# Expert places sorted by number, the lower half of the rows read back during the last scatter, one weight block ahead

**Profiler page.** The page is one execution under the profiler, slowest core; times in us unless marked ns, Lnnn a source line. Parts: engine busy times, 40 slices in busy tenths (PEclk is TensorE's granted clock), DMA queues, the critical chain, the costliest instruction groups (busy, mean ns, idle before and its releaser), DMA issues.

```text
span 1107.8 us, 17642 instructions
## 1 busy us (share of the span) xinstructions
PE 1034.2 (93%) x6734; PEld 732.8 (66%) x6734; DVE 419.3 (38%) x1363; ACT 228.5 (21%) x714; POOL 253.2 (23%) x417
## 2 busy tenths in 40 slices
PE   6999999999999989879999899999998999998984
PEld 6877777885555545468768687687887555554542
DVE  1244454442333322242343433435455333432225
ACT  4234442110000000023232323322311000000002
POOL 3613332011222222123121221212211122221213
PEclk9999999999999999999999999999999999999998
DMA  9413041679999999986311312218067999999996
GB/s 311 135 43 115 1 190 46 264 266 358 418 419 416 418 420 420 399 309 198 119 59 31 114 31 96 68 69 333 25 259 250 402 418 419 418 415 420 418 414 264
DMA packets 73335, 282.15 MB, mean 255 GB/s; under 512 B 10410, under 2 KB 37114, under 8 KB 47200
## 3 DMA queue, kind: packets, MB, share of 16 engines
q1 hardware_dynamic: 58768, 249.31, 57.3%
q0 software_dynamic: 14480, 31.65, 8.2%
HBM read 268.66 MB, written 28.70 MB: 268 GB/s over the span
## 4 chain that ended last, share of the span: by engine, by line
PE 82%; DMA 11%; DVE 3%; issue 2%; ACT 1%; SPq 0%; POOL 0%; DVEq 0%; POOLq 0%; ACTq 0%
PE ps L1877 23%; PE ps L2184 17%; PE ps L1869 11%; PE ps L2196 9%; DMA area<-in_w_up 8%; PE ps L2169 3%; PE ps L2415 2%; PE ps L1849 2%; PE ps L2077 2%; PE ps L2191 2%; PE ps L2062 2%; PE ps L1940 1%; PE ps L2092 1%; DMA area<-y_scratch 1%; PE ps L2381 1%
## 5 line engine op out<-in xcount | busy, mean ns | idle before, releaser
L1877 PE MATMUL ps<-area 128*128 128x256 f32 x1152 | 265.6, 383 | 8.1 <-DVE area L1700 3.0
L2184 PE MATMUL ps<-area 128*64 128x256 f32 x976 | 226.6, 386 | 17.4 <-DMA area<-in_w_up 8.4
L1877 PEld LDWEIGHTS ps<-area 128*128 128x128 f32 x1152 | 213.9, 191 | 40.4 <-issue 5.5
L2185 PE MATMUL ps<-area 128*64 128x256 f32 x944 | 219.5, 386 | 0.0
L2184 PEld LDWEIGHTS ps<-area 128*64 128x64 f32 x976 | 130.3, 138 | 82.3 <-issue 18.9
L715 POOL DMA_INDIRECT y_scratch<-area,idx_i x64 | 63.8, 998 | 332.7 <-DVE area L1553 286.8
L1869 PE MATMUL ps<-area 128*128 128x272 f32 x512 | 123.5, 395 | 3.9 <-DVE area L1712 3.9
L2185 PEld LDWEIGHTS ps<-area 128*64 128x64 f32 x944 | 126.0, 138 | 0.0
L2196 PE MATMUL ps<-area 128*64 128x512 f32 x236 | 114.1, 606 | 4.8 <-issue 4.0
L1538 DVE SCALAR_TENSOR_TENSOR area<-ps,area 64x256 f32<-64x256 f32 x64 | 31.4, 490 | 220.4 <-ACT area L1024 220.4
L2197 PE MATMUL ps<-area 128*64 128x512 f32 x236 | 114.2, 606 | 0.0
(11 more groups left out here) (252 smaller groups left out, 1207.4 us busy)
## 6 DMA issues: line engine op xcount, KB each, us to landing
area<-in_w_gate SPq DMA_DIRECT2D x61, 1024.0 KB, 24.6
area<-in_w_up SPq DMA_DIRECT2D x59, 1024.0 KB, 21.5
area<-in_w_down SPq DMA_DIRECT2D x59, 1024.0 KB, 27.6
area<-in_w_b_qkv SPq DMA_DIRECT2D x12, 1024.0 KB, 8.6
area<-y_scratch SPq DMA_DIRECT2D x8, 1024.0 KB, 10.1
area<-in_w_a_qkv SPq DMA_DIRECT2D x6, 1024.0 KB, 13.1
hid<-in_w_down SPq DMA_DIRECT2D x6, 1024.0 KB, 21.7
hid<-in_w_up SPq DMA_DIRECT2D x6, 1024.0 KB, 28.1
```

Source lines behind the costliest of these rows:

```text
L1877: ins = nc.tensor.matmul(ps[:r, bank, at_col:at_col + F], x[:, k, COL[t]:COL[t] + r], w[:, k, :], start=k == k0, stop=k == k1 - 1)
L2184: nc.tensor.matmul(ps[0:CAP, bank, 0:F], x[:, k, :], wg[:, k, :], start=k == 0, stop=k == KD - 1)
L2185: ins = nc.tensor.matmul(ps[CAP:P, bank, 0:F], x[:, k, :], wu[:, k, :], start=k == 0, stop=k == KD - 1)
```

**Timings so far.**

| what | value |
|---|---|
| median of 3 runs | 1114.23 us (1111.59 to 1115.54) |
| profiled execution | 1109.56 us, span 1107.8 us |
| busy TensorE / VectorE / ScalarE / GpSimd | 1034.2 / 419.3 / 228.5 / 253.2 us |
| DMA | 282.15 MB, mean 255 GB/s |
| share of TensorE, DMA, VectorE in the chain that ended last | 82%, 11%, 3% |

**Computes.**

```python
def hier_moe(h, w_rg, b_rg, w_re, b_re, w_gate, w_up, w_down):
    ...
    g_hot = jax.nn.one_hot(g_idx, N_GROUPS, dtype=jnp.float32)
    el_sel = jnp.einsum('nge,ng->ne', el, g_hot)
    pe = jax.nn.softmax(el_sel, axis=-1)
    top_v, top_i = lax.top_k(pe, TOP_K_IN_GROUP)
    top_v = top_v / jnp.sum(top_v, axis=-1, keepdims=True)
    gate_e = jnp.sum(jax.nn.one_hot(top_i, EXPERTS_PER_GROUP, dtype=jnp.float32) * top_v[..., None], axis=1)
    gate = g_hot[:, :, None] * (g_prob[:, None] * gate_e)[:, None, :]
    y = jnp.zeros_like(x)
    for g in range(N_GROUPS):
        a = jnp.einsum('nd,edf->nef', x, w_gate[g])
        u = jnp.einsum('nd,edf->nef', x, w_up[g])
        hh = jax.nn.silu(a) * u * gate[:, g, :, None].astype(x.dtype)
        y = y + jnp.einsum('nef,efd->nd', hh, w_down[g])
    return y.reshape(b_, t, d)
...
        hp = hp + hier_moe(rms_norm(hp, norm_ffn[i]), ...)
```

**Patch.** The two experts of a row are now placed by number: place 0 holds the lower-numbered expert's result, place 1 the other's. The gates are sorted to match by gates_by_expert, run by VectorE during the second expert. Each read of a tile is split in two. Lower places (all five tiles in layer 1, two in layer 0) are read once all scatters but that of the last expert have landed; the last expert can only be a row's higher one. The other lower places and the higher places are read after the last scatter. VectorE's sum is split into add_lower and add_higher, TensorE's products likewise. The first weight block of layer 1 is loaded ahead of all these reads, the second among them. GpSimd makes the gate diagonals before the last but one scatter, not after all experts, and two idle products at the end are gone. A semaphore per tile counts the lower reads, and the count shares the weight slots' semaphores.

```diff
--- before.py
+++ after.py
@@ -213,13 +213,17 @@
 
 
 A_LOADS, MOE_LOADS, B_LOADS = weight_loads()
-WHERE, BEFORE = {}, {}
+WHERE, BEFORE, HALF_IN = {}, {}, []
 turns, owner = {}, {}
-for weight, slot_name in A_LOADS + MOE_LOADS[0] + B_LOADS + MOE_LOADS[1]:
-    turns[slot_name] = turns.get(slot_name, 0) + 1
-    WHERE[weight] = slot_name, 16 * turns[slot_name]
-    BEFORE[weight] = owner.get(slot_name)
-    owner[slot_name] = weight
+for layer, loads in enumerate((A_LOADS + MOE_LOADS[0], B_LOADS + MOE_LOADS[1])):
+    for weight, slot_name in loads:
+        turns[slot_name] = turns.get(slot_name, 0) + 1
+        WHERE[weight] = slot_name, 16 * turns[slot_name]
+        BEFORE[weight] = owner.get(slot_name)
+        owner[slot_name] = weight
+    for slot_name in ("N0", "N1", "W0", "X0", "X1"):
+        turns[slot_name] += 1
+    HALF_IN.append([(slot_name, 16 * turns[slot_name]) for slot_name in ("N0", "N1", "W0", "X0", "X1")])
 assert [MOE_SLOTS[layer][(LEFT_OUT + j) % NSLOT] for layer in range(2) for j in range(3)] == ["R4", "R5", "S0"] * 2
 
 
@@ -332,7 +336,8 @@
     yout = [part(M1 + 1792 + 512 * i, OUT_HALF) for i in range(2)] + [part(R_G, OUT_HALF)]
     assert M1 + 1792 + 2 * 512 <= slot_at["W0"] and slot_at["W0"] + SLOT <= M0
     ovw = part(R_R + 4 * SLOT, 3, SLOT)
-    y2b = [part(2 * D * i, 2, D) for i in range(3)] + [part(R_X + 2 * D * i, 2, D) for i in range(2)]
+    y2b = [[part(D * at, D) for at in pair] for pair in ((0, 1), (2, 3), (5, 4))] \
+        + [[part(R_X + D * at, D) for at in pair] for pair in ((0, 1), (2, 3))]
     assert 6 * D <= slot_at["M"] and 4 * D <= KD * N
 
 
@@ -419,6 +424,7 @@
         sem("r_mm"), sem("r_exp"), sem("r_hot"), sem("r_before"), sem("r_sel"), sem("r_slots"), sem("r_idx"))
     r_d, r_sum = sem("r_d"), sem("r_sum")
     r_clear = sem("r_clear")
+    half_in = [[(w_ready[name], value) for name, value in x] for x in HALF_IN]
     ones = cst[:, C_ONE:C_ONE + P]
     before = cst[:, C_BEFORE:C_BEFORE + P]
     slot_no = cst[:, C_SLOT:C_SLOT + CAP].unsqueeze(1).broadcast_to([P, 2, CAP])
@@ -543,6 +549,9 @@
                 sp.wait_ge(*last_use(BEFORE[key]))
             load(key)
 
+        def y_rows_of(t, c):
+            return y2_dram[4 * COL[t]:4 * COL[t] + 4 * ROWS[t], :].rearrange("(p c) d -> p (c d)", c=4)[:, D * c:D * c + D]
+
         def moe_loads(layer):
             s = ov[layer]
 
@@ -588,15 +597,32 @@
                 for i in SUM_PE:
                     sp.wait_ge(tile_in[TILES[4][i]], 64)
                 sp.sem_inc(prepared, 1)
-            for b in range(2):
-                sp.wait_ge(scat[b], NE // 2 * (layer + 1) * 16)
-            for i, t in enumerate(TILES[2 * layer + 2]):
-                r = ROWS[t]
-                sp.dma_start(y2b[t][:r, :, :],
-                             y2_dram[4 * COL[t]:4 * COL[t] + 4 * r, :].rearrange("(p c) d -> p (c d)", c=4)
-                             .rearrange("p (a b) -> p a b", b=D)).then_inc(tile_in[t], 16)
-                if layer == 0 and i < 2:
-                    load_after_owner(B_LOADS[i][0])
+
+            tiles = TILES[2 * layer + 2]
+
+            def rows_of_lower(i):
+                sp.dma_start(y2b[tiles[i]][0][:ROWS[tiles[i]], :], y_rows_of(tiles[i], 0)).then_inc(half_in[layer][i][0], 16)
+
+            def rows_of_higher(i):
+                sp.dma_start(y2b[tiles[i]][1][:ROWS[tiles[i]], :], y_rows_of(tiles[i], 1)).then_inc(tile_in[tiles[i]], 16)
+
+            for t in range(4):
+                sp.wait_ge(tile_in[t], 32 * (layer + 1))
+            if layer == 0:
+                load_after_owner(B_LOADS[0][0])
+            sp.wait_ge(gu_mm, NE * (layer + 1))
+            sp.wait_ge(scat[0], NE // 2 * (layer + 1) * 16)
+            sp.wait_ge(scat[1], (NE // 2 * (layer + 1) - 1) * 16)
+            early = NT if layer else 2
+            for i in range(early):
+                rows_of_lower(i)
+            sp.wait_ge(scat[1], NE // 2 * (layer + 1) * 16)
+            for i in range(NT):
+                rows_of_higher(i)
+                if i + 1 >= early and i + 1 < NT:
+                    rows_of_lower(i + 1)
+                if layer == 0 and i == 1:
+                    load_after_owner(B_LOADS[1][0])
 
         def rows_in(t):
             sp.dma_start(hid[:ROWS[t], t, :], I["x_prompt"][0, P * t:P * t + P] if t < 4 else I["x_sample"][0]) \
@@ -744,6 +770,13 @@
                     extra = pool.value_load(ov_i[0:1, layer:layer + 1], min_val=0, max_val=MAX_EXTRA)
                     with pool.If(extra > 0):
                         overfull_gather(0, xg_extra)
+                if layer and e == NE - 2:
+                    pool.wait_ge(d_mm, NE * layer + e)
+                    for i in SUM_PE:
+                        for c in range(2):
+                            ins = nc.gpsimd.tensor_scalar(gate_diag[i][c], ident, gw[:, c, TILES[4][i]:TILES[4][i] + 1],
+                                                          1.0, ALU.mult, ALU.mult)
+                    ins.then_inc(prepared, 1)
                 scatter(e)
                 if e == OV_AFTER:
                     with pool.If(extra > 0):
@@ -866,12 +899,6 @@
             norm_small(3, i)
         moe(1)
 
-        pool.wait_ge(ye_sb, 2 * NE)
-        for i in SUM_PE:
-            t = TILES[4][i]
-            for c in range(2):
-                ins = nc.gpsimd.tensor_scalar(gate_diag[i][c], ident, gw[:, c, t:t + 1], 1.0, ALU.mult, ALU.mult)
-        ins.then_inc(prepared, 1)
         for i in range(NT):
             norm_small(4, i)
         pool.wait_ge(y_out[0], 16 * 4)
@@ -1266,6 +1293,8 @@
             nc.vector.memset(lg, 0.0)
             nc.vector.memset(both, 0.0)
             nc.vector.memset(where, 0.0)
+            nc.vector.memset(first_of[:, :, 1, 0:2], 0)
+            nc.vector.memset(chosen, 0.0)
             nc.vector.memset(gtop, 0.0)
             nc.vector.memset(etop, 0.0).then_inc(r_clear, 1)
 
@@ -1388,7 +1417,9 @@
                     pen[:r, t, :].unsqueeze(2).broadcast_to([r, G, EPG]), ALU.add))
                 own(dve, nc.vector.max(etop[:r, t, :], em[:r, t, :]))
                 own(dve, nc.vector.max_index(first_of[:r, t, 1, :], etop[:r, t, :], em[:r, t, :]))
-                own(dve, nc.vector.tensor_copy(chosen[:r, t, 1:3], first_of[:r, t, 1, 0:2]))
+                nc.vector.tensor_tensor(chosen[:r, t, 1:2], first_of[:r, t, 1, 0:1], first_of[:r, t, 1, 1:2], ALU.min)
+                own(dve, nc.vector.tensor_tensor(chosen[:r, t, 2:3], first_of[:r, t, 1, 0:1], first_of[:r, t, 1, 1:2],
+                                                 ALU.max))
                 for c in range(2):
                     ins = nc.vector.tensor_scalar(hot[c][:r, t, :], iota_e[:r, :], chosen[:r, t, 1 + c:2 + c], None,
                                                   ALU.is_equal)
@@ -1517,8 +1548,26 @@
             own(dve, nc.vector.reciprocal(per_tile(9), per_tile(8)))
             own(dve, nc.vector.tensor_scalar(per_tile(10), per_tile(5), 1.0, None, ALU.add))
             own(dve, nc.vector.reciprocal(per_tile(11), per_tile(10)))
-            own(dve, nc.vector.tensor_tensor(gw[:, 0, 0:NT], per_tile(9), per_tile(11), ALU.mult))
-            own(dve, nc.vector.tensor_tensor(gw[:, 1, 0:NT], gw[:, 0, 0:NT], per_tile(5), ALU.mult))
+            own(dve, nc.vector.tensor_tensor(rs[:, 0, 0:NT], per_tile(9), per_tile(11), ALU.mult))
+            own(dve, nc.vector.tensor_tensor(rs[:, 1, 0:NT], rs[:, 0, 0:NT], per_tile(5), ALU.mult))
+
+            def gates_by_expert():
+                for k in range(2):
+                    ins = nc.vector.tensor_copy(rs[:, 2 + k, 0:NT], first_of[:, :, 1, k])
+                own(dve, ins)
+                for k in range(2):
+                    for c in range(2):
+                        ins = nc.vector.tensor_tensor(rs[:, (6, 8)[k] + c, 0:NT], chosen[:, :, 1 + c], rs[:, 2 + k, 0:NT],
+                                                      ALU.is_equal)
+                own(dve, ins)
+                for k in range(2):
+                    for c in range(2):
+                        ins = nc.vector.tensor_tensor(rs[:, (6, 8)[k] + c, 0:NT], rs[:, (6, 8)[k] + c, 0:NT], rs[:, k, 0:NT],
+                                                      ALU.mult)
+                own(dve, ins)
+                for c in range(2):
+                    ins = nc.vector.tensor_tensor(gw[:, c, 0:NT], rs[:, 6 + c, 0:NT], rs[:, 8 + c, 0:NT], ALU.add)
+                own(dve, ins)
 
             def x_copy(e):
 
@@ -1622,6 +1671,8 @@
 
             x_copy(0)
             for e in range(NE):
+                if e == 1:
+                    gates_by_expert()
                 if e == OV_AFTER + 1:
                     with dve.If(extra > 0):
                         overfull_x(0)
@@ -1665,13 +1716,19 @@
                     overfull_h(o)
                     overfull_y(o)
 
-        def combine(layer, t):
-
+        def add_lower(layer, t):
+            r = ROWS[t]
```

(43 more changed lines are left out.)

**After the run.** Run time went up by 0.54%.

| what | before | changed |
|---|---|---|
| median, same chip | 1111.92 us (7 runs) | 1117.24 us (7 runs, 1115.9 to 1120.77) |
| ratio to before | 1 | 1.0054, 95% interval 1.0035 to 1.0072 |
| profiled execution / span | 1109.56 / 1107.8 us | 1119.89 / 1118.1 us |

Of these, 4.5 us stand ahead of layer 0's last scatter, which is issued at 476.91 us instead of 472.37; in the trace of a kernel with the same code up to there (the first experiment) it is issued at 472.56. Stretches of the traces are therefore compared by their own length.

The account below looks back on a forecast made before the run. The prediction took the stretch from each layer's last scatter to the rows read back as what the change acts on. Gains of 0.5 us (layer 0) and 4 (end), less 0.3, made 4.2 us: about 1110.0 us, range 1106.0 to 1113.5.

Parts of the forecast that it names:

- the step on the end: End of layer 1: early lower halves bring the last landing 1 to 1.5 us forward; overlapping gains counted as 4 us.
- The step on layer 0: End of layer 0's experts: tile ready some 4 us sooner, at most 1.1 us comes through, 0.5 us counted.
- The cap: Layer 0: idle products of 5.38 and 2.42 us stay, ending at 482.7 against 483.81, so at most 1.1 us gained.
- The 3.9 us counted for three sums: End of layer 1: three of VectorE's six sums, 3.9 us, leave its crowded tail; part of the 4 us.
- half of TensorE's 3.71 us: End of layer 1: TensorE keeps half of 3.71 us; one of the overlapping gains counted together as 4 us.
- The step on gates and routing: Routing steps and second expert: one more small operation per routing step and a dozen for sorted gates cost 0.3 us.
- The way named for the other side: Both layers: early reads hold up the last scatter by 2 us or more, giving 1115 us; slower had chance 0.07.

Follow-up runs that it names:

- the first experiment: Changed kernel with only layer 1's first weight block put back behind the first higher read, early lower reads kept; 1114.92 us, ratio 1.0032 to the kernel before.

**Why the prediction was wrong.**

It forecast 1110.0 us, within 1106.0 to 1113.5, from a base of 1114.23 (three runs; seven gave 1111.92). The kernel took 1117.24 us, 0.54% more than before where 0.2 to 0.4% less was expected.

**Two parts of the change cost the time, in like measure: the weight block moved ahead, and the tiles read in halves.** Of the 6.0 us lost by the ratio, 2.4 went when the block was put back alone (1114.92 us), and 3.6 stayed, with the halves and the lesser parts of the change; the intervals of the two ratios overlap (1.0035 to 1.0072 and 1.0006 to 1.0058), so that split is rough.

The block, in layer 0: it is issued 1.24 us before the last scatter, and that scatter takes 6.84 us from issue to landing instead of 2.40. TensorE's idle products start only at that landing, so the first key product of the next layer comes 17.6 us after the scatter's issue instead of 13.8; in a second trace of the same layer-0 code it was 16.3. With the block put back alone the scatter took 2.41 us and that stretch 14.9 us, so about 1.4 to 2.7 us of it are the block's. Where the lower reads of layer 0 were late in both kernels, putting the block back took the scatter from 4.71 to 2.40 us, the stretch from 19.3 to 15.3 and the time from 1121.58 to 1116.54 us.

The halves: with neither the block nor an early read ahead of layer 0's last scatter the kernel still took 1116.54 us, 0.47% more than before, and in two kernels with all reads late, which differ in nothing but this, the reads of the end took 16.1 us in halves and 13.2 us whole. What they cost is told at the step on the end.

**The step on layer 0 failed in what it left out.** It said that the idle products let at most 1.1 us of an earlier tile come through and allowed about 0.6 us for a scatter held up by the early reads: a gain of 0.5 us. The cap was read rightly: in the changed kernel the products run 8.53 us without a break, where the forecast had 7.80, and the tile is there before they end. But the weight block was booked as a gain, and it was not asked when it would be issued nor what else was in the queues then: the block alone ahead cost the scatter 2.3 us (4.71 against 2.40). The early reads without the block did no harm to it (2.41 us), though they were issued 1.28 us after it there and 0.45 us after it in the changed kernel; behind the block they added 2.1 us (6.84 against 4.71).

**The step on the end failed in sign.** It forecast a last landing 1 to 1.5 us earlier, and 4 us in all. Counted from the issue of the last scatter, the last rows landed after 17.3 us instead of 16.0. The lower reads did start 2.3 us ahead of the higher ones, but from 1 to 5 us after the first issue half rows of 4 KB moved at 229 and then 203 GB/s, where whole rows of 8 KB moved at 266 and then 426, and they fell back once more later. From the first issue to the last landing the reads took 16.0 us instead of 13.0; in five other kernels with half rows it was 15.8 to 16.1 us, in the other one with whole rows 13.2. The same slow opening, 252 and 211 GB/s, was there with no scatter beside it. And as all lower halves went first, the first tile's second sum began 13.0 us after the scatter's issue instead of 7.5.

The 3.9 us counted for three sums taken out of VectorE's tail, and half of TensorE's 3.71 us, did not come through: the three sums ran in time that was idle anyhow, the rest of the tail stood closer together, later, and from the last landing to the last scaling it took 7.6 us instead of 7.3. From the last scatter's issue to the last scaling it took 24.9 us instead of 23.3, and 25.6 to 26.8 us in three other kernels with the same end. Reading the halves late there made it 27.1 us: the early start is worth 0.3 to 2.2 us by these traces, less than the halves cost. That half rows lengthen the reads is shown by the traces of the eight kernels (15.8 to 16.1 us in all six with half rows, 13.0 and 13.2 in the two with whole rows), and two of these kernels differ in nothing else. Between these two the stretch to the last scaling grew from 23.7 to 25.5 us; their times, 1112.76 and 1113.91 us, are too close to show it, so what the halves cost in the end is known only roughly.

**The step on gates and routing held, as far as the runs can tell.** Forecast at 0.3 us; alone, with the early diagonals, they gave a ratio of 1.0011, between 0.9996 and 1.0025, that is 1.2 us and not clear of nothing.

**The way named for the other side** was a last scatter held up by 2 us or more in both layers by early reads, to 1115 us. A held-up scatter it was, but in layer 0 alone, by the block in the first place, and by 4.4 us; layer 1's, with early reads beside it and no block, landed after 2.8 us, and after 2.9 before. At 0.07, the chance of slower was far too low for a change that puts three kinds of transfers beside the one that everything waits for.

**Open.** Why the scatter stood still is not settled. In the four microseconds after its issue its queue moved 1 packet and the other 1069, all 1024 pieces of the block among them; the scatter's 79 others followed. The Trainium skill ("DMA: Bandwidth & Descriptors", section "Queues, rings and completion order") says that each transfer engine takes turns between queues, a whole packet at a time, of some 9 to 17 descriptors and at most 64. An estimate from these figures: the block's 1024 pieces, spread evenly over 16 engines, are 64 for each, so turns of 9 to 17 would have let the scatter in after about a quarter of the block, and only turns at the ceiling hold it up for all of it. The trace shows it held up until the block was through, but no run here changes the size of the pieces, so that this is the reason is not shown. Nor is it known how often the block goes out ahead: it waits for the rows of the residual, and these landed 1.2 to 1.4 us ahead of the last scatter's issue in four of the eight kernels' traces, all three with the block moved ahead among them, and 0.8 us behind it in the other four. Nor is it known why half rows open slowly.

**What to carry to other kernels.**

Before a transfer is moved "into idle time", read from the trace when its issue will fall and which transfer the next stage waits for at that moment: a megabyte in small pieces issued 1.24 us ahead of a short scatter, with early reads behind it, delayed that scatter by 4.4 us, more than the 4.2 us that the whole change was to gain. Before a read is split to start half of it early, ask whether the halves move as fast as the whole and whether the first consumer gets its complete piece no later; here neither held (the reads took 16.0 us instead of 13.0, and the first tile's second sum began 13.0 us after the last scatter's issue instead of 7.5). And where a fixed sequence (here idle products) starts at an event, that event's time counts, and not what is made ready before the sequence ends.

**What the runs showed of the hardware that was not expected.**

A scatter that moved 0.13 to 0.14 MB, 2.40 us from issue to landing, took 4.71 us behind a block of 1 MB in 1024 pieces and 6.84 us with 1 MB of half rows behind that block, but 2.41 us with the half rows alone, issued 1.28 us after it. Reads of 4 KB out of every 8 KB moved at 203 to 277 GB/s from 1 to 5 us after the first issue, with the transfer engines 76 to 96% busy, and at 363 to 410 GB/s in the next two microseconds, with one more fall to 264 and 358 in the two traces that are shown that far; whole rows of 8 KB, the same tensor, moved at 258 and 266 from 1 to 3 us after the first issue and at 406 to 434 GB/s after that. TensorE, idle for 8.57 us while it waited for the late scatter, had its clock granted at 0.50, the lower level (1.2 GHz), when it began its 13 idle products. They took 8.53 us, and 7.24 in the other trace of the same layer-0 code, where the clock rose sooner (7.80 before, in two pieces):

```profile
482.00:484.00 2.00, 0.12 (x1) 0.15 (x1) 0.47 (x1) 0.00 (x0) 0.00 (x0) 0.50 0.85 343
484.00:486.00 2.00, 2.00 (x5) 1.65 (x6) 0.81 (x1) 0.00 (x0) 0.00 (x0) 0.50 0.73 141
486.00:488.00 2.00, 2.00 (x6) 1.56 (x6) 0.00 (x0) 0.00 (x0) 0.00 (x0) 0.50 0.88 301
488.00:490.00 2.00, 2.00 (x8) 1.66 (x7) 1.54 (x2) 0.00 (x0) 0.00 (x0) 0.67 0.93 312
```

In that other trace the products began at 484.84 us:

```profile
486.00:488.00 2.00, 2.00 (x7) 1.61 (x6) 0.00 (x1) 0.00 (x0) 0.00 (x0) 0.58 0.94 283
488.00:490.00 2.00, 2.00 (x11) 1.74 (x11) 0.66 (x1) 0.00 (x0) 0.00 (x0) 1.00 1.04 338
```
